# Turning attention maps by a product with a diagonal of gate over sum, in place of scaling them on VectorE and transposing them

**Profile.** One profiled execution on the slowest core, in us unless ns is written; L12 is line 12 of the kernel. 1 busy time (PEld: TensorE's weight loads), 2 busy tenths in 40 slices (PEclk: granted clock), 3 DMA queues, 4 the chain that ended last, 5 costly groups with the idle time before them and its releaser, 6 DMA issues. The chain is left out here.

```text
span 1725.9 us, 18678 instructions
## 1 busy us (share of the span) xinstructions
PE 1505.8 (87%) x7224; PEld 767.5 (44%) x7224; DVE 361.2 (21%) x864; ACT 290.2 (17%) x619; POOL 77.9 (5%) x109
## 2 busy tenths in 40 slices
PE   7999999999999878878799999669789878899880
PEld 4444445566555645644345575433223323233330
DVE  3101010001322154456210213511001001010015
ACT  3000001022322124446200113100000000000001
POOL 0000000001000000000000000001010110011000
PEclk9999999999999789969899999879998888898895
DMA  8374224422420057400933123879999999899965
GB/s 342 134 315 184 98 95 148 160 86 104 176 111 13 23 180 227 157 25 1 330 125 110 86 98 141 318 296 393 403 358 386 412 383 401 333 400 413 404 258 186
DMA packets 113805, 380.20 MB, mean 220 GB/s; under 512 B 17460, under 2 KB 55388, under 8 KB 83048
## 3 DMA queue, kind: packets, MB, share of 16 engines
q1 hardware_dynamic: 108050, 343.27, 52.8%
q0 software_dynamic: 5552, 27.89, 4.7%
q10 hardware_dynamic: 144, 8.26, 1.1%
HBM read 390.41 MB, written 26.49 MB: 242 GB/s over the span
## 5 line engine op out<-in xcount | busy, mean ns | idle before, releaser
L2250 PE MATMUL bank<-W,hT_e 128*64 128x512 f32 x576 | 272.1, 628 | 47.1 <-DMA w_u<-in_w_exp_up 46.3
L2251 PE MATMUL bank<-w_u,hT_e 128*64 128x512 f32 x576 | 272.1, 628 | 0.0
L2250 PEld LDWEIGHTS bank<-W,hT_e 128*64 128x64 f32 x576 | 80.9, 144 | 231.4 <-issue 163.0
L2267 PE MATMUL bank<-W,actT 128*64 128x512 f32 x576 | 160.0, 719 | 9.0 <-ACT actT L2278 9.0
L721 PE MATMUL bank<-subT,w 128*128 128x504 f32 (+1 forms) x320 | 132.5, 544 | 0.0
L490 PE MATMUL bank<-raw,hT 128*128 128x512 f32 (+1 forms) x320 | 131.6, 573 | 0.6 <-PEq L243 0.6
L490 PE MATMUL bank<-w_in,hT 128*128 128x512 f32 (+2 forms) x320 | 123.7, 547 | 0.0
L1621 PE MATMUL bank<-W,mixT 128*128 128x512 f32 x256 | 113.2, 603 | 1.6 <-DVE mixT L1856 1.6
L2267 PEld LDWEIGHTS bank<-W,actT 128*64 128x64 f32 x576 | 47.5, 163 | 108.5 <-issue 102.9
L490 PEld LDWEIGHTS bank<-raw,hT 128*128 128x128 f32 x320 | 61.5, 193 | 67.5 <-issue 67.3
L490 PEld LDWEIGHTS bank<-w_in,hT 128*128 128x128 f32 x320 | 60.4, 190 | 61.0 <-issue 61.0
(11 more groups left out here) (378 smaller groups left out, 1574.0 us busy)
## 6 DMA issues: line engine op xcount, KB each, us to landing
W<-in_w_exp_down SPq DMA_DIRECT2D x76, 1024.0 KB, 21.8
W<-in_w_exp_gate SPq DMA_DIRECT2D x72, 1024.0 KB
w_u<-in_w_exp_up SPq DMA_DIRECT2D x72, 1024.0 KB
raw<-in_w_in SPq DMA_DIRECT2D x3, 4096.0 KB
W<-in_w_out SPq DMA_DIRECT2D x3, 4096.0 KB, 13.5
w_in<-in_w_in SPq DMA_DIRECT2D x2, 4096.0 KB, 14.6
k_in<-in_cache_sel_k SPq DMA_DIRECT2D x64, 128.0 KB, 2.2
v_in<-in_cache_sel_v SPq DMA_DIRECT2D x64, 128.0 KB, 3.4
```

Source lines behind the costliest of these rows:

```text
L2250: pe.matmul(bank[4 + u][0:NS, :], hT[:, u, c, :], w_g[:, c, :], start=(c == 0), stop=(c == KC - 1))
L2251: mm = pe.matmul(bank[4 + u][UP, :], hT[:, u, c, :], w_u[:, c, :], start=(c == 0), stop=(c == KC - 1))
L2267: mm = pe.matmul(bank[2 * u + n // 2][lane, :], actT[:, q, :], w_d[:, u, q, 512 * n:512 * n + 512], start=(q == 0), stop=(q == 3))
```

**Starting point.**

| | before |
|---|---|
| median of 3 runs | 1726.37 us (1722.33 to 1726.40) |
| the profiled execution | 1727.74 us, span 1725.9 us |
| TensorE (PE) busy | 1505.8 us, 87% |
| VectorE (DVE) busy | 361.2 us, 21% |
| ScalarE (ACT) busy | 290.2 us, 17% |
| sample attention, 600 to 742 us: PE, DVE, ACT busy | 114.93, 67.89, 51.87 us; granted clock 0.90; DMA share 0.60 |
| prompt attention, 742 to 832 us: PE, DVE, ACT busy | 65.07, 57.12, 53.77 us; granted clock 0.80; DMA share 0.10 |

**Task.**

```python
def masked_softmax(s, mask):
    s = jnp.where(mask, s, NEG_INF)
    m = jnp.max(s, axis=-1, keepdims=True)
    e = jnp.where(mask, jnp.exp(s - m), 0.0)
    return e / jnp.maximum(jnp.sum(e, axis=-1, keepdims=True), 1e-30)

# in each branch
p = masked_softmax(s, mask)
o = jnp.einsum('ngqtk,nkgd->ntgqd', p.astype(v.dtype), v)
# then
o_nsa = gates[..., 0:1] * o_cmp + gates[..., 1:2] * o_sel + gates[..., 2:3] * o_win
```

**Modification.** In both attentions the maps stay as ScalarE's exponential left them. VectorE writes in each step a diagonal matrix per branch (sample attention) or per map (prompt attention): the identity times gate over sum. TensorE turns each block of a map by a product with that matrix in place of a transpose with the identity, so that the scaling happens in the turn. The sample attention gets a new buffer for two steps' diagonals; the prompt attention puts its diagonals into two tensors that are free by then. VectorE waits for the turns of two steps back before it overwrites a diagonal, and the sample step has one signal for both branches in place of two.

```diff
--- before.py
+++ after.py
@@ -861,6 +861,7 @@
             s_neg = sb(scope, "s_neg", [P, 2])
             s_new = sb(scope, "s_new", [P, 2])
             s_sum = sb(scope, "s_sum", [P, 2])
+            spread = sb(scope, "s_spread", [P, 2, 2, P])
             pT = sb(scope, "pT", [P, 15, P])
             k_loaded, q_ready, key_scored, s_taken, exp_ready, p_ready, p_turned, p_copied, o_kept, vc_ready, cp_ready = (
                 sem("s_" + x) for x in ("k_loaded", "q_ready", "key_scored", "s_taken", "exp_ready", "p_ready",
@@ -973,14 +974,14 @@
                         if left:
                             scores(b + 1)
                         for n, blocks in enumerate(PBLOCKS):
-                            if n % 2 == 0:
-
-                                pe.wait_ge(p_ready, b * 2 + 1 + n // 2)
+                            if n == 0:
+                                pe.wait_ge(p_ready, b + 1)
                             if n >= 2:
 
                                 pe.wait_ge(p_copied, b * 4 + n - 1)
                             for k, (slot, off, width) in enumerate(blocks):
-                                mm = pe.transpose(bank[6 + n % 2][0:width, k * P:k * P + P], s[:, u, off:off + width], ident)
+                                mm = pe.matmul(bank[6 + n % 2][0:width, k * P:k * P + P], s[:, u, off:off + width], spread[:, u, off // S_W, :],
+                                               start=True, stop=True)
                             mm.then_inc(p_turned, 1)
                         if left > 1:
                             turn_keys(b + 2)
@@ -1080,8 +1081,10 @@
                         dve.wait_ge(exp_ready, b * 2 + 2)
                         own.link(dve.reciprocal(s_sum[:, :], s_sum[:, :]))
                         own.link(dve.tensor_tensor(s_sum[:, :], s_sum[:, :], gates_ht[:, b, 1:3], ALU.mult))
-                        for n, (a, z) in enumerate(BRANCHES):
-                            dve.tensor_scalar(s[:, u, a:z], s[:, u, a:z], s_sum[:, n:n + 1], None, ALU.mult).then_inc(p_ready, 1)
+                        if b >= 2:
+                            dve.wait_ge(p_turned, b * 4 - 4)
+                        dve.tensor_tensor(spread[:, u, :, :], ident.unsqueeze(1).to_broadcast([P, 2, P]), s_sum[:, :].unsqueeze(2).to_broadcast([P, 2, P]),
+                                          ALU.mult).then_inc(p_ready, 1)
 
                     def compressed(b):
                         dve.tensor_copy(pT[0:NCS, 14, :], cmp_pT[:, b, :]).then_inc(cp_ready, 1)
@@ -1157,6 +1160,8 @@
             w_s = qr_flat[:, 0:SG * P].rearrange("p (g t) -> p g t", g=SG)
             wsT = qr_flat[:, SG * P:2 * SG * P].rearrange("p (g t) -> p g t", g=SG)
             bd = qr_flat[0:NS, 0:SG * NS].rearrange("p (g b t) -> p g b t", g=SG, b=NB)
+            weigher = [kcT[:, :, :].rearrange("p c n -> p (c n)")[:, 0:NJ * P].rearrange("p (y q) -> p y q", q=P),
+                      qr_flat[:, NJ * P:2 * NJ * P].rearrange("p (y q) -> p y q", q=P)]
             b_s = sb(scope, "b_s", [SG, P])
             b_new = sb(scope, "b_new", [SG, NS])
             rep = sb(scope, "rep_s", [NS, SG * NT + SG])
@@ -1217,7 +1222,7 @@
                             if what == "keys":
                                 pe.wait_ge(p_ready, n + 1)
                                 for y in range(4):
-                                    mm = pe.transpose(to[:, y * P:y * P + P], maps[n % 4][:, y, x * P:x * P + P], ident)
+                                    mm = pe.matmul(to[:, y * P:y * P + P], maps[n % 4][:, y, x * P:x * P + P], weigher[n % 2][:, y, :], start=True, stop=True)
                             else:
                                 pe.wait_ge(c_ready, 1)
                                 for h in range(NJ):
@@ -1383,7 +1388,11 @@
                         dve.wait_ge(exp_ready, n + 1)
                         own.link(dve.reciprocal(stat[:, u, 2, :], stat[:, u, 1, :]))
                         own.link(dve.tensor_tensor(stat[:, u, 2, :].rearrange("p (g k) -> p g k", g=2), stat[:, u, 2, :].rearrange("p (g k) -> p g k", g=2), gate, ALU.mult))
-                        dve.tensor_tensor(maps[u][:, :, 0:keys], maps[u][:, :, 0:keys], stat[:, u, 2, :].unsqueeze(2).to_broadcast([P, 4, keys]),
+                        if n >= 2:
+                            dve.wait_ge(turned, G_BEFORE[n - 1])
+                        elif n == 1:
+                            dve.wait_ge(ws_turned, 2)
+                        dve.tensor_tensor(weigher[n % 2], ident.unsqueeze(1).to_broadcast([P, 4, P]), stat[:, u, 2, :].unsqueeze(2).to_broadcast([P, 4, P]),
                                           ALU.mult).then_inc(p_ready, 1)
 
                     def compressed():
```

**Predicted.** Transposes and key loads bound the sample attention; VectorE's scaling bounds about every second late prompt step. Gains of 0 to 0.8 and 1.6 us sum to 1.6 to 2.4 us: 1724.5 us, range 1718.5 to 1730.

**Outcome.** Run time went up by 0.89%.

The changed kernel took 1740.24 us (median of 4 runs, 1737.21 to 1746.92) against 1725.44 us for the kernel before on the same chip (4 runs, 1722.33 to 1726.40). The ratio is 1.0089 with a 95% interval of 1.0065 to 1.0114: 14.8 us slower.

What follows compares the result with a forecast made beforehand.

Steps and rivals of the forecast that it cites:

- That TensorE's time doesn't change: Prompt attention turns: eight 128-column transposes take 1.06 us, a product of four times 256 columns 1.03 us, so nothing changes.
- The way to a slower kernel: Prompt's second half: 64 products hiding weight loads worse by 0.1 us each add 6.4 us, about 1731 us; slower chance 0.12.
- That transposes and key loads set the step of the sample attention: Sample attention: 0.8 us less VectorE work per step is off the path; only the first step may gain, 0 to 0.8 us.
- That the prompt attention's loop is set by other things in every second step: Prompt's second half: 0.53 us less VectorE work helps about every second step, ScalarE's copies and product order pace others; 1.6 us.
- the small gain of 1.6 us: Prompt attention's second half: three steps in which TensorE waits for the scaling pass on VectorE's 0.53 us saving.
- That VectorE's new waits ask for turns already over: VectorE's added waits for turns: those turns are already over; no cost was put on them.
- The sum: Both attentions together: 1.6 to 2.4 us gained, about 0.1%, hardly distinguishable from no change.

**Why the prediction was wrong.**

The main cause of the measured 14.8 us is that a float32 product of a 128x128 block is two records on TensorE, each with a weight load of its own, where the transpose that it replaced is one. Each turn takes about twice as long: eight turns take 2.02 us in place of 1.06 us. With nothing changed but transposes turned into products with the identity, the kernel took 1739.85 us, ratio 1.0089 to the kernel before, the same as the changed kernel; with every transpose merely issued twice it took 1735.54 us, ratio 1.0063. TensorE's clock is not the cause: over the whole sample and prompt attention it was granted 0.89 and 0.80 before and 0.91 and 0.83 after.

**That TensorE's time doesn't change.** This is the step that failed: the prediction put the turns' extra time on TensorE at nothing. It compared eight transposes of 128 columns in 1.06 us with a row of four records of 256 columns in 1.03 us and read the four records as four products. They are two. The code makes two products per call there, and each product is recorded twice. Lines of the kernel before show it when held against the loops: the products of that row, the scores of the prompt attention and its turns, with the number of records behind x.

```profile
L1283 PE MATMUL bank<-Z,qr_bd x16: 379/379/634, 761.2 to 781.4; 128*128 128x256 f32 x16
```

```profile
L1207 PE MATMUL bank<-kT,qrT x64: 376/629/793, 735.2 to 801.8; 64*128 64x256 f32 x32, 64*128 64x512 f32 x32
```

```profile
L1220 PE MATMUL bank<-const,ps x48: 272/273/473, 749.6 to 810.6; 128*128 128x128 f32 x48
L1220 PE MATMUL bank<-const,q_bd x48: 272/273/444, 758.7 to 814.7; 128*128 128x128 f32 x48
```

Four calls with two products each are 8 products, in 16 records. Sixteen steps with two score products each are 32 products, in 64 records. Eight steps with four turns and eight with eight are 96 turns, in 96 records. Read so, two products of 256 columns in 1.03 us make an estimated 0.26 us for one of 128 columns, about twice the 0.13 us of a transpose; the changed kernel then showed 2.02 us for eight. The Trainium skill, "TensorE: Matmul & The Clock Gate", Terms, says of the transpose mode that it is four times faster for float32. Here it was 1.9 times faster, 1.06 us against 2.02 us, and the measurement decides.

**The way to a slower kernel.** As the strongest way to a slower kernel the prediction named a product that hides its weight load worse than a transpose does, 6.4 us in the prompt attention's second half. The direction came about, and weight loads are longer (a median of 0.192 us against 0.141 us), but whatever that costs is the smaller part: the doubled records alone, with every transpose issued twice, gave 9.7 us of the 14.0 us that products with the identity cost.

**That transposes and key loads set the step of the sample attention.** In part right. A step's turns grew from about 2.3 us to 3.9 us, 1.6 us in each of eight steps, but the stage grew by 4.6 us only, since TensorE had waited for key loads before. That room was about 1 us in a step, by these numbers an estimate, and it was used up: from the second step on none waited for keys and TensorE set the pace, 14.55 us five times in a row where it had been 13.0 to 15.8 us. With every transpose issued twice, about 1 us more in a step, the stage took 140.7 us, as before; with products it took 145.7 us. The last two steps load no keys and had no such room: their turns lie 8.3 us apart in place of 7.0 us. With the change in this stage alone the kernel took 1730.36 us, ratio 1.0013 (0.9992 to 1.0034).

**That the prompt attention's loop is set by other things in every second step.** Right for the small gain of 1.6 us it was used for, as far as the profiles tell: a wait for VectorE fell from 1.79 to 1.25 us. With products and the scaling still on VectorE this stage took 104.8 us, with products and diagonals 103.1 us and, where the sample attention was left as before, 101.0 us; so the shorter VectorE work gave 1.7 to 3.8 us. With plain transposes beside the diagonals the stage took 91.1 us in place of 93.6 us. But the same chain, VectorE to the turn to ScalarE's copy, carries what the turn loses: the stage went from 93.6 to 103.1 us, and ScalarE's waits for turned maps from 21.8 to 30.6 us. No wait for a load was there to absorb it, and with the change in this stage alone the kernel took 1732.34 us, ratio 1.0050 (1.0028 to 1.0072).

**That VectorE's new waits ask for turns already over.** Not in the last step of the prompt attention: there VectorE waited 3.7 us for the turns of two steps back before it wrote its last diagonal. It cost nothing that shows, as TensorE came to that diagonal 2.6 us after it was written. With plain transposes beside the diagonals and their waits, the sample and prompt attention took 138.7 and 91.1 us, no longer than the 140.9 and 93.6 us of before.

The sum lacked its largest term, the turns' longer time on TensorE: by itself, with transposes turned into products with the identity, 14.0 us (1739.85 against 1725.86 us). The range ended at 1730 us and left no room for it.

**What to carry to other kernels.**

Before a transpose is replaced by a product "that does more in the same instruction", count the records of both in the trace against the loops in the code: a float32 product here is two records and a transpose one, and a group of four records may be two products. Work moved from an engine with room to one that stands between two others in a pipelined loop can be paid at every step; here 0.53 us less on VectorE was exchanged for 0.96 us more on TensorE in the same chain. Where a stage waits for a load, that wait is the limit of what it can absorb: here about 1 us in a step was absorbed, 1.6 us was not.

**What the runs showed of the hardware.**

- A float32 transpose of a 128x128 block took 0.272 us for a single record and 1.06 us for eight in a row; products of the same size took 2.02 us for eight, in sixteen records, and the same transposes issued twice 1.94 us. In the sample attention fourteen products took 3.91 us and fourteen transposes issued twice 3.30 us. So the product's two records cost somewhat more than two transposes.
- TensorE's granted clock at the start of the prompt attention differed between the profiles: over its first 8 us it was 0.59 before and 0.50 after, and the same first eight score records took 1.14 us before and 2.08 us after, that is, at the higher and the lower of the clock's two levels. This is about 1 us of the 9.5 us that the stage grew, and it comes before the first turn of the change. The kernel with plain transposes beside the diagonals was granted 0.51 there and took 91.1 us for the stage.
- The large VectorE operation of the prompt attention was worth more than its waits told: cut to 0.166 us in each of sixteen steps, it made the stage 9.7 us shorter, while the turns' waits for it fell by 5.4 us only (15.8 to 10.4 us). Replacing it by a diagonal of 0.69 us was worth 1.7 to 3.8 us. Part of it comes from the first half, where the diagonal saves nothing: the fourth step's turns began 25.8 us after the start of the stage in place of 30.0 us. TensorE's clock rose earlier there too, and how much of the 4.2 us that is was not tried.
